# Waits between the first loads: SyncE asks for a transfer when an earlier one has landed

## The diff under test

Twelve waits are added on SyncE, the first one ahead of its tenth transfer. Each holds the next transfer back until an earlier one has landed. `w_loaded[s]` counts landings in stage `s` (for units 0 to 3 the second halves), `first_w_in[n]` the landing of the first half of unit `n`. Destinations, sizes, order and number of the transfers stay as they were.

```diff
                 load_first(sp, 1, 1)
                 load_half(sp, 2, 1)
                 load_first(sp, 1, 2)
+                sp.wait_ge(w_loaded[0], 16)
                 load_half(sp, 3, 0)
+                sp.wait_ge(first_w_in[1], 16)
                 load_half(sp, 3, 1)
+                sp.wait_ge(w_loaded[1], 16)
                 units(N_KG + 0)
+                sp.wait_ge(w_loaded[2], 16)
                 load_xt(sp, 0)
+                sp.wait_ge(first_w_in[3], 16)
                 load_xt(sp, 1)
+                sp.wait_ge(w_loaded[3], 16)
                 units(N_KG + 1)
+                sp.wait_ge(w_loaded[STAGE_OF[N_KG]], 16 * STAGE_TURN[N_KG])
                 load_xt(sp, EDGE)
                 for n in range(N_KG + 2, GATED):
+                    sp.wait_ge(w_loaded[STAGE_OF[n - 2]], 16 * STAGE_TURN[n - 2])
                     units(n)
                 for dst, src in ((cst[:], consts), (setup_sb, setup[:, S_ROW:SETUP]), (sinki[:], sinks), (vld[:], valid)):
                     sp.dma_start(dst, src).then_inc(c_in, 16)
```

## The computation

```python
hn = rms_norm(h, norm1_w[l])
proj = hn @ w_in[l]
sq, sk, sv, gq, gk, gv, gg, glr = jnp.split(proj, bounds, axis=-1)
swa_out = swa_sink_attention(...)      # window 128, sinks, meta tokens
gla_o = chunk_causal_gla(...)          # gated state, chunks of 64
mix = jnp.concatenate([swa_out, rms_norm(gla_o, gla_norm_w[l]) * jax.nn.silu(gg)], axis=-1) @ w_out[l]
h = h + mix
hn2 = rms_norm(h, norm2_w[l])
h = h + (jax.nn.silu(hn2 @ w_gate[l]) * (hn2 @ w_up[l])) @ w_down[l]
return rms_norm(h[:, META_PAD + N_META:], final_norm_w)
```

## The kernel as it stood

| | before |
|---|---|
| median of 3 runs | 400.6 us |
| the profiled execution, its time | 401.03 us |
| the profiled execution, span of the slowest core | 399.2 us |
| spans of the 8 cores | 397.9 to 399.2 us |
| TensorE busy | 390.1 us (98%) |
| VectorE busy | 280.6 us (70%) |
| ScalarE busy | 238.4 us (60%) |
| moved by DMA | 69.27 MB, mean 174 GB/s |
| a 512 KB load of a unit, median from ask to landing, whole kernel | 4.3 us |

### One profiled run, no edit

How to read it: one execution, slowest core, us unless ns; L and a number is a source line. 1 busy time by engine, 2 the same in 40 slices (tenths; PEclk the granted TensorE clock), 3 DMA queues, 4 the chain that set the end, 5 groups by cost and what they waited for, 6 DMA issues and landing times.

```text
span 399.2 us, 6182 instructions; the slowest of 8 cores (397.9 to 399.2 us)
## 1 busy us (share of the span) xinstructions
PE 390.1 (98%) x2257; PEld 332.5 (83%) x2257; DVE 280.6 (70%) x449; ACT 238.4 (60%) x421; POOL 38.8 (10%) x54
## 2 busy tenths in 40 slices
PE   8989999999999999999999999999999999999994
PEld 3878988799899888898888888888888888888883
DVE  2779978878888856769867585666666566666644
ACT  4784489788877646756556555454554546455523
POOL 0055101213131200200200000000000000000001
PEclk9999999999999999999999999999999999999998
DMA  7994951494773065537634965565556565553002
GB/s 179 291 289 148 274 189 67 159 300 155 241 265 98 0 189 187 158 113 199 217 103 163 267 202 172 198 183 189 191 179 206 172 199 179 194 192 124 2 0 106
DMA packets 21501, 69.27 MB, mean 174 GB/s; under 512 B 2656, under 2 KB 3936, under 8 KB 21472
## 3 DMA queue, kind: packets, MB, share of 16 engines
q1 hardware_dynamic: 20816, 67.83, 54.4%
q10 hardware_dynamic: 656, 1.05, 0.9%
HBM read 67.83 MB, written 1.05 MB: 173 GB/s over the span
## 4 chain that ended last, share of the span: by engine, by line
PE 88%; DMA 3%; issue 2%; SPq 2%; DVE 2%; ACT 2%; POOL 0%; ACTq 0%
PE bank L368 19%; PE bank L369 18%; PE bank L370 18%; PE bank L1363 17%; PE bank L1364 9%; DMA stage<-in_w 3%; PE bank L765 1%; PE bank L773 1%; SPq L350 1%; SPq L525 1%; DVE w_lo L342 1%; ACT w_hi L333 0%; PE bank L1284 0%; PE bank L660 0%; PE bank L681 0%
## 5 line engine op out<-in xcount | busy, mean ns | idle before, releaser
L1363 PE MATMUL bank<-xo,w_hi 128*128 128x512 f32 x216 | 77.2, 398 | 0.0
L1364 PE MATMUL bank<-xo,w_lo 128*128 128x256 f32 x216 | 60.6, 281 | 0.0
L340 DVE TENSOR_TENSOR w_lo<-stage,w_hi 128x1024 fp32r<-128x1024 f32 x36 | 44.1, 1225 | 14.0 <-ACT w_hi L331 12.8
L368 PE MATMUL bank<-wkg_hi,xt_lo 128*128 128x272 f32 (+2 forms) x158 | 50.6, 320 | 0.0
L370 PE MATMUL bank<-wkg_hi,xt_hi 128*128 128x272 f32 (+2 forms) x158 | 49.9, 316 | 0.0
L369 PE MATMUL bank<-wkg_lo,xt_hi 128*128 128x272 f32 (+2 forms) x158 | 49.9, 316 | 0.0
L1363 PEld LDWEIGHTS bank<-xo,w_hi 128*128 128x128 f32 x216 | 40.6, 188 | 9.9
L331 ACT ACTIVATE w_hi<-stage 128x1024 fp32r<-128x1024 f32 x36 | 38.0, 1057 | 17.3 <-PE bank L370 17.3
L340 DVE TENSOR_TENSOR wkg_lo<-stage,wkg_hi 128x1024 fp32r<-128x1024 f32 x26 | 32.8, 1263 | 18.3 <-ACT wkg_hi L331 18.3
L1364 PEld LDWEIGHTS bank<-xo,w_lo 128*128 128x128 f32 x216 | 40.8, 189 | 0.4
L368 PE MATMUL bank<-w_hi,xo 128*128 128x512 f32 (+1 forms) x96 | 37.5, 391 | 1.7 <-DVE w_lo L342 1.3
(11 more groups left out here) (258 smaller groups left out, 877.6 us busy)
## 6 DMA issues: line engine op xcount, KB each, us to landing
stage<-in_w SPq DMA_DIRECT2D x70, 512.0 KB, 4.3
lead<-in_w SPq DMA_DIRECT2D x16, 512.0 KB, 4.2
xt_in<-in_xt SPq DMA_DIRECT2D x14, 512.0 KB, 5.4
stage<-in_x SPq DMA_DIRECT2D x9, 512.0 KB, 5.0
x_in<-in_x SPq DMA_DIRECT2D x6, 512.0 KB, 6.3
stage<-in_first_w SPq DMA_DIRECT2D x4, 256.0 KB, 8.6
x_own<-in_x SPq DMA_DIRECT2D x2, 512.0 KB, 5.4
stage<-in_w SPq DMA_DIRECT2D x2, 408.0 KB, 10.7
```

Source lines behind the costliest of these rows:

```text
L340: ins = nc.vector.tensor_tensor(lo, stage[STAGE_OF[n]][:, c], hi.bitcast(F32), ALU.subtract)
L368: nc.tensor.matmul(o, a_l, b_h, start=first, stop=False)
L1363: nc.tensor.matmul(bank[:, b, :], hi[:, c], n2[:, k, :, :].rearrange("p s n -> p (s n)"), start=k == 0, stop=False)
L1364: ins = nc.tensor.matmul(bank[:, b, 0:2 * P], lo[:, c], n2[:, k, 0, :], start=False, stop=k == KT - 1)
```

## On the chip

New time over old: 1.0065, so slower.

The changed kernel takes 403.34 us (median of 6 runs, 402.68 to 419.24) where the kernel before takes 400.57 us (6 runs, 400.25 to 400.95). The ratio is 1.0065, 95% interval 1.0050 to 1.0081: slower by 2.6 us. In some executions one die or both showed a lower granted clock and the time was 15 us or more longer, as in the run of 419.24 us, and such executions are left out of the ratios and of the medians further down.

What follows compares the result with a forecast made beforehand. The first 30 us were taken as bound by loads until TensorE has enough to do, then by TensorE. Losing most of 1.3 us of TensorE idle time, likely 1.0, gave 400.6 - 1.0 = 399.6 us, range 398.7 to 401.1.

Steps and rivals of the forecast that it cites:

- The DMA engines are full from 5 to 25 us, so waits can't raise their throughput. They can change what is moved first.: Early loads: some 0.9 MB of later transfers were moved ahead of q2's last packets; with the waits they are not queued.
- the gain: TensorE's two idle times on the early loads: most of them lost, minus 1.3 us at best, minus 1.0 us likely.
- I estimate that q2 lands 1 to 2 us sooner, with kvg2 behind it: Weight loads landing near 21.56 us: sooner by 1 to 2 us, so ScalarE and VectorE begin splits about 1 us sooner.
- TensorE's wait for the low parts: TensorE idles for low parts of q2 and kvg2, as ScalarE waits 1.7 us for q2; two idle times, 1.3 us total.
- Nothing else on the path is added; the waits stand on the load queue: SyncE's load queue: the waits add no time to the path, and units behind kvg2 have some slack.
- The rival of the prediction: Early loads: engines run dry with 0.8 MB asked for, q2 and kvg2 land 1.5 us later, about 402.1 us; slower 0.18.
- TensorE is busy throughout afterwards, so the gain should reach the end: TensorE after the early loads: the likely 1.0 us carries through to the end, 400.6 to 399.6 us.

## Afterwards

### Why the prediction was wrong

The prediction was 399.6 us (398.7 to 401.1); measured were 403.34 us.

**The main cause.** With too little asked for, the DMA engines ran partly dry: 1.4 and then 1.0 MB were asked for and not yet landed, in the mean of the cores, where it had been 3.2 and 2.4 MB (12 to 20 and 20 to 28 us). From 12 to 28 us a core moved 269 and 220 GB/s (means of the 8 cores, 8 us each) instead of 298 and 310, which is 3.9 MB instead of 4.9; 1 MB is 3 us of loading at 300 GB/s. It comes out in two places. First, all that SyncE asks for behind the held transfers is late: xt 4, a tile of frames of 512 KB, reached ScalarE at 38.6 us instead of 33.9 (means), past its slack, and on the slowest core VectorE's scaling of the kvg product (kvg_tok), which stands behind xt 4's split in its program, started at 43.3 us instead of 40.6; TensorE waited 1.72 us for it and 0.56 us for what follows from it, and the slowest span grew by 2.5 us (401.7 against 399.2). Second, q2, a unit of weights, lands late on some cores in some runs: with the seven waits up to q2 and xt EDGE alone (402.3 us) TensorE of one core waited 2.36 us for it, and behind that wait its granted clock was 0.50 for 3 us, another 1.4 us lost. That q2 is the whole way of these seven waits is read from that kernel's one trace, where the mean core came to the same point 0.7 us later and ended 0.7 us later; no run isolates it. The five waits behind them alone gave 402.60 us; both are beside 401.14 us for the kernel before. Ten waits of the same kind that let some 2 MB stay outstanding took 400.29 us beside 400.76 for the kernel before.

**"The DMA engines are full from 5 to 25 us, so waits can't raise their throughput. They can change what is moved first."** was half true. The first part holds, but the sum took for granted that the waits would not lower it either, and put that term at nothing. This is the step that failed: measured were 269 and 220 GB/s instead of 298 and 310. The doubt was in the prediction itself: a 512 KB load took 4.3 us from ask to landing, and 0.8 MB in 4.3 us is under 0.2 MB per us, against the 0.3 that the engines were moving. The prediction used just this for its rival, at 402.1 us, and gave slower a chance of 0.18. It should have been the likeliest case, since it rests on a division of two numbers at hand, while the gain needed the throughput to stay. The division was too harsh in size: more than 0.8 MB stayed outstanding, and the rates fell less far than to 0.19. The Trainium skill, page "DMA: Bandwidth & Descriptors", section "Anatomy of one DMA — SWDGE (gpsimd) path", gives a fixed part of about 2 us for a transfer beside its bytes, and half efficiency at some 860 KB. Its fit is for the GpSimd path, and by it 512 KB alone would be an estimate of 3.2 us; this kernel's loads are asked for by SyncE, and the median of the 512 KB loads of units was 3.5 us over the whole changed kernel, so the trace is near it.

**"I estimate that q2 lands 1 to 2 us sooner, with kvg2 behind it"**, because later transfers are no longer moved ahead of them: the mechanism is real, but it needs a window that keeps the engines full. With the last five waits alone q2 landed at 19.6 us instead of 20.5 and kvg2 at 21.6 instead of 23.0 (means of the cores). In the changed kernel the early waits took this back: q2 was asked for 4 to 5 us later and landed at 20.4 us, and kvg2 landed at 22.6 us in the mean, a gain of 0.4 us; TensorE's wait for the low parts stayed (1.0 us on the slowest core, 1.3 before), and it came to its next step, the sums of squares, within 0.1 us of the time before (35.6 us). The term was also sized on one core: the landing of q2 at 21.56 us and the 1.3 us of idle time are those of the slowest core of one execution, the worst of the eight; in the mean of the cores q2 landed at 20.5 us, and such idle times from 20 to 35 us came to 0.5 us.

**"Nothing else on the path is added; the waits stand on the load queue"** missed what the queue holds behind them. A wait in an in-order queue also delays transfers that have no wait: the constants were asked for 7 us later, xt 3 and xt 4 2.3 us later on the slowest core and 3.6 us in the mean. With these asks alone moved late the time hardly changed (401.42 against 401.14 us), as xt 4 had some 3 us in hand; with the units pushed late as well, and so still in the queue ahead of it, xt 4 came another 1.6 us later, and that was past the slack. When the splits of xt 3 and xt 4 were moved behind kvg_tok, the late five waits cost nothing that can be measured (401.52 against 401.48 us).

**The rival of the prediction**, that the engines run dry between a landing and the next data, named the cause rightly, and its 402.1 us is nearer. But it had q2 and kvg2 land 1.5 us later as the way; in the profiled execution they did not (20.4 and 22.6 us in the mean, 20.5 and 23.0 before), and the loss came by xt 4.

**"TensorE is busy throughout afterwards, so the gain should reach the end"**: a busy share of 1.00 in a window of TensorE says that it was never held up so far, not that the engine feeding it has time in hand. VectorE was busy for 4.85 of 5 us from 35 to 40 on the slowest core before.

What stays open: how much of the loss falls to q2 and how much to xt 4 in each run of the changed kernel. In its one profiled execution the first part cost nothing in the mean; the experiments with half of the waits say about half each. Open as well is why the early seven waits still moved only some 230 GB/s from 16 to 20 us, when up to 3.1 MB were outstanding again.

### What to carry to other kernels

Before a queue of loads is throttled, divide the bytes that stay in flight by the measured time from ask to landing, and compare it with the rate at which the loads are moved; a window below that rate makes every later transfer late. Here the division gave 0.19 MB per us, and 0.22 to 0.27 were measured against 0.30 to 0.31 before, so it warned rightly and overstated the size. Then go down the in-order queue behind the last wait and give each transfer there its slack, with the engine that stands waiting for it in program order: the price may fall on a transfer that the change doesn't touch. On several cores the time is that of the slowest, so look at the spread: here, in the profiled executions, the mean core lost 1.1 us and the slowest 2.5.

### What the runs showed of the hardware

- TensorE's granted clock fell to half (0.50, the 1.2 GHz level of 2.4) from about 26.0 to 29.2 us on core 7 of the kernel with the early seven waits, right behind its 2.36 us of idle time; seven matmuls there followed each other at 0.43 us instead of 0.23, about 1.4 us lost beyond the idle time itself. It fell in the same way on core 7 of the kernel with the late five waits, from 11.6 to 14.7 us, right behind 2.04 us of idle time that ended at 10.3 us, ahead of all that these waits hold back. On no other core of the nine kernels did it fall in the first 100 us; the longest idle time among them was 1.72 us (core 1 of the changed kernel). The Trainium skill, page "TensorE: Matmul & The Clock Gate", section "Part 1: The HAM clock gate (the "warmup" mystery)", has the clock go to 1.2 GHz when the array has been idle; the trace agrees in the level and in the idle time ahead of it.
- Transfers that are asked for in a burst took long even when the engines weren't full: xt 4 of the changed kernel's core 1 took 10.86 us from ask to landing, while its core moved 200 to 239 GB/s with a DMA share of 0.71 to 0.77.
- Transfers asked for later delay earlier ones of the same queue: with the last five waits alone kvg2 was asked for 5.2 us later than before (16.6 against 11.4 us in the mean), and landed 1.4 us sooner (21.6 against 23.0), with less asked for behind it.
